# A streaming encoder layer on eight cores: one final scaling ahead of the fourth v statistic, and a new order in the last stage

## The chip, the cores and the metric

The kernel runs on the 8 cores of one Trainium2 chip, each with its own share of the batch and without talk between cores. The metric is the device time in microseconds of the slowest core. Shown are the median of three runs and one profiled execution.

## The reference

One inference step of a one-layer encoder. For each of 32 prompt sequences (2048 frames of 1024 channels) and 16 sample streams (16 frames each):

```python
h = rmsnorm(x, norm_g) * (1.0 + scale[:, None]) + shift[:, None]
z = h @ w_in                       # 7 column sections of 512: u v ga | q f i gb
v = layernorm(v, ln_v_g, ln_v_b)
...
a_out = u * sp.reshape(Bsz, L, A_WIDTH).astype(u.dtype) * jax.nn.silu(ga)   # sp: v mixed over 128 frames
...
o, S_fin = hgrn2_chunkwise(qf, kf, vf, log_f, S0, block)
b_out = rmsnorm(o, gnorm).reshape(Bsz, L, B_WIDTH) * jax.nn.silu(gb)
out = jnp.concatenate([a_out, b_out], axis=-1) @ w_out
x = x + gate[:, None] * out
y = rmsnorm(x, g_final) * (1.0 + scale_f[:, None]) + shift_f[:, None]
```

`hgrn2_chunkwise` is a linear recurrence: it keeps a 128x128 state for each of 4 heads, which decays and takes a new product with every block of frames. Besides y the outputs are the final states and the sample's normalised v.

## The kernel before, in words

Each core takes 4 prompt sequences and 2 sample streams. The work is cut into 17 groups: groups 0 to 15 (`NP` = 16) are 512 prompt frames each, four to a sequence, as four tiles of 128 rows; group 16 is the sample, 64 rows of which 32 are used. A software pipeline runs 16 stages (`pe_iter`, `act_iter`, `dve_iter`, `pool_iter`, one for each `it`) and then a tail written out by hand (`pe_tail` and so on). In stage `it`, group g = it is projected, p = it-1 is mixed, projected out and added to x, and q = it-2 is normalised for the last time and stored. In the tail g is the sample, p = 15, q = 14.

The order of work on each engine is fixed by hand. The engines are TensorE (PE), VectorE (DVE), ScalarE (ACT), GpSimd (POOL) and SyncE (SP), which issues nearly all DMAs, in order. They meet only at semaphores: an instruction waits for a count, and what stands behind it on its engine waits with it.

PE writes into eight PSUM banks in turn (`take`, line 288): a tile takes the next bank and waits until the reader of the tile that last had it is done. Four tiles of v open a stage (`pe_v`), each eight matmuls over HT, the transposed h; then four tiles of f, with two state products (`pe_ds`) after every second one, then q, gb, ga, u and i, with attention (`pe_att`), read-out (`pe_o`) and the output projection (`pe_out`) of group p between.

The layer norm of v goes through four engines. DVE takes statistics of each v tile (`dve_bn`: line 1024 into STATS, its aggregate at 1025 into MV). POOL makes variance + eps (LNV, line 1339) and its inverse root (RSV, line 1343) for all four tiles at once in `pool_rsv`. DVE makes -mean times root (NB, line 1033). ACT evicts the four v banks with it (VH, line 706), and only that frees them for the tiles that come eight later. For the sample, ACT evicts the one v bank twice (VH, then VHF at line 710), and the second one frees it.

The final norm of group q: ACT squares x and sums (line 661), POOL makes LN and the inverse root RST (`pool_rst2`, lines 1350 and 1353), DVE scales x by root and g_final ("fin", `dve_fin`, line 1059, one for each tile, 128x1024 in place), POOL adds the shift (`pool_y`, line 1361), SP stores it (`sp_y`). For group 15 roots are made tile by tile (`pool_rst2t`, lines 1460 and 1463), and DVE adds the shift of its last tile itself (`dve_yl`, line 1259).

The state: `dve_st` (line 1100) makes state n from state n-1 and the product in PSUM; `pool_sbf` (line 1380) decays state n-1 into bf16 for the read-out. Each waits for the other's step before. In the sample, `pool_so` (line 1387) decays the two final states, and SP stores them.

With a new sequence (stages 5, 9, 13) the gate rows change, and w_out times gate is made anew: eight products on DVE (`dve_wout`, line 1049), 128x1024 each, k = 0 to 7, spread over the stage. The gate rows come by a broadcast DMA into MIXB (line 1630), the w_out rows by DMA into four slots that the products free. These are the "gating" stages below, the others the "plain" ones.

The POOL order at a stage's start: `pool_rst2(q)`, `pool_rsv(g)`, three state decays, `pool_y(q, 0)`.

Of the kernel before, what the change touches and what calls it, by code (L numbers as in the profile page):

```python
# [11 lines left out]
NSEQ = 4  # L12
# [45 lines left out]
def build():  # L58
# [103 lines left out]
    def xr(p, t):  # L162

        return two(XS) if GR[p].smp else XL[t] if p == NP - 1 else two(X[:, t, :])
# [196 lines left out]
    def pe_v(pe, g, t):  # L361
        if live(g):
            if t < GR[g].NT:
                pe.wait_ge(d_ht[t].sem, d_ht[t].done(g))
            pe_tm(pe, g, "v", t, OV, s_v, (s_vf, 1) if GR[g].smp else (s_vh, s_vh.at(g, t)))
# [167 lines left out]
    def pe_tail(pe):  # L533

        g, p = NP, NP - 1
        pe_v(pe, g, 0)
        for h in range(4):
            pe_att(pe, p, h)
        pe_ds(pe, p, 0)
        for h in range(4):  # L540
            pe_fm(pe, g, "f", h, OF, s_f, (s_th, s_th.at(g, h)))
        pe_ds(pe, p, 2)
        for h in range(4):
            pe_fm(pe, g, "q", h, OQ, s_q, (s_qs, s_qs.at(g, h)))
        pe_ds(pe, p, 4)
        for h in range(4):
            pe_fm(pe, g, "gb", h, OGB, s_gb, (s_sgb, s_sgb.at(g, h)))
        pe_ds(pe, p, 6)
        pe_tm(pe, g, "i", 0, OI, s_i, (s_ib, s_ib.at(g, 0)))
        for h in range(4):  # L550
            pe_fm(pe, g, "ga", h, OGA, s_ga, (s_sg, s_sg.at(g, h)))
        for cg in range(4):
            pe_fm(pe, g, "u", cg, OU, s_u, (s_ug, s_ug.at(g, cg)))
            pe_sp(pe, g, cg)
        pe_o(pe, p, 0)
        pe_o(pe, p, 1)
        pe_out(pe, p, 0, "a")
        pe_out(pe, p, 1, "a")
        pe_ms(pe, p, 0)
        pe_ms(pe, p, 1)  # L560
        pe_o_done(p, 0)
        pe_o(pe, p, 2)
        pe_o(pe, p, 3)
        pe_out(pe, p, 2, "a")
        pe_ms(pe, p, 2)
        pe_ms(pe, p, 3)
        pe_o_done(p, 2)
        pe_out(pe, p, 3, "a")
        for h in range(4):
            pe_att(pe, g, h)  # L570
        for i in range(4):
            pe_out(pe, p, i, "b")
        pe_out_done(p)
        pe_o(pe, g, 0)
        pe_o(pe, g, 1)
        pe_out(pe, p, 4, "ab")
        pe_ms(pe, g, 0)
        pe_ms(pe, g, 1)
        pe_o_done(g, 0)
        pe_out(pe, p, 5, "ab")  # L580
        pe_o(pe, g, 2)
        pe_o(pe, g, 3)
        pe_out(pe, p, 6, "ab")
        pe_ms(pe, g, 2)
        pe_ms(pe, g, 3)
        pe_o_done(g, 2)
        pe_out(pe, p, 7, "ab")
        pe_ds(pe, g, 0)
        pe_out(pe, g, 0, "ab")
        pe_out(pe, g, 1, "ab")  # L590
# [264 lines left out]
    def act_tail(act):  # L855
        g, p, q = NP, NP - 1, NP - 2
        act_sq2(act, q, 0)
        act_vh(act, g)
        for h in range(4):
            act_f(act, g, h)  # L860
        for h in range(4):
            act_q(act, g, h)
        act_sq2(act, q, 1)
        for h in range(4):
            act_gb(act, g, h)
        act_ib(act, g, 0)
        act_wos(act, 0)
        act_sq2(act, q, 2)
        for h in range(4):
            act_ga(act, g, h)  # L870
        act_sq2(act, q, 3)
        act_wos(act, 1)
        for h in range(4):
            act_ln(act, g, h)
        act_osq(act, p, 0)
        act_osq(act, p, 1)
        for h in range(4):
            act_kk(act, g, h)
        act_rl(act, p, 0)
        act_rl(act, p, 1)  # L880
        act_re(act, p, 0)
        act_re(act, p, 1)
        act_osq(act, p, 2)
        act_osq(act, p, 3)
        act_e(act, g, 0)
        act_e(act, g, 1)
        act_rl(act, p, 2)
        act_rl(act, p, 3)
        act_re(act, p, 2)
        act_re(act, p, 3)  # L890
        act_e(act, g, 2)
        act_e(act, g, 3)
        for k in range(2, 5):
            act_wos(act, k)
        act_sq2(act, p, 0)
        act_sq2(act, p, 1)
        for h in (0, 2):
            act_osq(act, g, h)
            act_osq(act, g, h + 1)
            act_rl(act, g, h)  # L900
            act_rl(act, g, h + 1)
            act_re(act, g, h)
            act_re(act, g, h + 1)
            if h == 0:
                act_wos(act, 5)
        act_wos(act, 6)
        act_wos(act, 7)
        act_sq2(act, p, 2)
        act_sq2(act, p, 3)
        act_sq2(act, g, 0)  # L910
# [268 lines left out]
    def dve_iter(dve, it):  # L1179
        g, p, q = it, it - 1, it - 2  # L1180
        sq = it // 4 if it % 4 == 1 and it > 1 else -1
        dve_cast_w(dve, it, 1)
        for t in range(4):
            if t >= 2:
                dve_wout(dve, sq, t - 2)
            dve_bn(dve, g, t)
        dve_fin(dve, q, 0)
        dve_nb(dve, g)
        dve_cast_w(dve, it, 2)
        for n in range(4):  # L1190
            dve_st(dve, p, n)
            if n == 1:
                dve_fin(dve, q, 1)
                dve_wout(dve, sq, 2)
            if n == 3:
                dve_wout(dve, sq, 3)
                dve_fin(dve, q, 2)
        dve_cast_f(dve, it, 0)
        dve_xm(dve, g + 1, 0)
        dve_st(dve, p, 4)  # L1200
        dve_wout(dve, sq, 4)
        dve_h(dve, g + 1, 0)
        dve_cast_f(dve, it, 2)
        dve_st(dve, p, 5)
        dve_xm(dve, g + 1, 1)
        dve_cast_w(dve, it, 3)
        dve_st(dve, p, 6)
        dve_wout(dve, sq, 5)
        dve_h(dve, g + 1, 1)
        dve_cast_f(dve, it, 4)  # L1210
        dve_modr(dve, it, 0)
        dve_st(dve, p, 7)
        dve_att(dve, p, 0)
        dve_xm(dve, g + 1, 2)
        dve_cast_f(dve, it, 6)
        dve_att(dve, p, 1)
        dve_wout(dve, sq, 6)
        dve_att(dve, p, 2)
        dve_h(dve, g + 1, 2)
        dve_cast_f(dve, it, 8)  # L1220
        dve_cast_w(dve, it, 4)
        dve_att(dve, p, 3)
        dve_fin(dve, q, 3)
        dve_wout(dve, sq, 7)
        dve_modr(dve, it, 1)
        dve_cast_f(dve, it, 10)
        dve_modr(dve, it, 2)
        dve_vf(dve, g)
        dve_cast_w(dve, it, 5)
        dve_u(dve, g, 0)  # L1230
        dve_sp(dve, g, 0)
        dve_scan(dve, g, 0)
        dve_u(dve, g, 1)
        dve_sp(dve, g, 1)
        dve_cast_w(dve, it, 6)
        dve_u(dve, g, 2)
        dve_scan(dve, g, 1)
        dve_sp(dve, g, 2)
        dve_rn(dve, p, 0)
        dve_rn(dve, p, 1)  # L1240
        dve_u(dve, g, 3)
        dve_sp(dve, g, 3)
        dve_rn(dve, p, 2)
        dve_rn(dve, p, 3)
        for k in range(8):
            dve_wout(dve, 0 if it == 1 else -1, k)
        dve_xm(dve, g + 1, 3)
        dve_h(dve, g + 1, 3)
        dve_scan(dve, g, 2)
        for i in range(4):  # L1250
            dve_xr(dve, p, i)
        dve_scan(dve, g, 3)
        for i in range(4, 8):
            dve_xr(dve, p, i)
# [5 lines left out]

    def dve_tail(dve):
        g, p, q = NP, NP - 1, NP - 2
        dve_bn(dve, g, 0)
        dve_att(dve, p, 0)
        dve_att(dve, p, 1)
        dve_nb(dve, g)
        dve_att(dve, p, 2)
        dve_att(dve, p, 3)
        for n in range(8):
            dve_st(dve, p, n)  # L1270
        dve_u(dve, g, 0)
        dve_sp(dve, g, 0)
# [38 lines left out]
        dve_fin(dve, p, 3)  # L1311
        dve_yl(dve)
        dve_fin(dve, g, 0)

    def dve_program(dve):
        dve_prologue(dve)
# [147 lines left out]

    def pool_tail(pool):
        g, p, q = NP, NP - 1, NP - 2
        pool_rsv(pool, g)
        for n in range(8):
            pool_sbf(pool, p, n)
        pool_so(pool, p)  # L1470
        pool_rst2(pool, q)
# [14 lines left out]
        for t in range(3):  # L1486
            pool_rst2t(pool, p, t)
            pool_y(pool, p, t)
        pool_so(pool, g)
        pool_rst2t(pool, p, 3)  # L1490
        pool_rst2(pool, g)
        pool_y(pool, g, 0)

    def pool_program(pool):
        nc.gpsimd.memset(BM[:], 1.0)
# [108 lines left out]
    def sp_y(sp, q, t):  # L1604
        if not live(q):
            return
        if GR[q].smp:
            sp.wait_ge(s_y.sem, s_y.done(q))
            sp.dma_start(out=ys[0:16, :], in_=XS[0:16, :]).then_inc(d_ys.sem, 16)
            sp.dma_start(out=ys[16:32, :], in_=XS[32:48, :]).then_inc(d_ys.sem, 16)  # L1610
            return
# [40 lines left out]
    def sp_program(sp):  # L1652
# [117 lines left out]
        sp.dma_start(out=vso[16:32, :], in_=VHF[32:48, :]).then_inc(d_vso.sem, 16)  # L1770
        for t in range(3):
            sp_y(sp, NP - 1, t)
        sp.wait_ge(s_so.sem, NSEQ + 2)
        for i in range(2):
            sp.dma_start(out=sso[i].rearrange("h d v -> d h v"), in_=SSM[i]).then_inc(d_sso.sem, 16)
        sp_y(sp, NP - 1, 3)
        sp_y(sp, NP, 0)

        sp.wait_ge(d_sso.sem, 32)
# [76 lines left out]
```

## Time and profile before

| | us |
|---|---|
| median of 3 runs | 1344.6 (1344.12 to 1345.29) |
| the profiled execution | 1339.92 |
| its span, slowest core | 1338.3 |
| span over the cores | 1330.1 to 1338.3 |
| PE busy, core 0 | 1175.9 (88%) |
| DVE busy, core 0 | 995.0 (74%) |
| POOL busy, core 0 | 770.6 (58%) |
| ACT busy, core 0 | 734.1 (55%) |

The profile is of core 0, the slowest, unless a row names another core. A line of the timeline gives the start, the duration, the engine, the line of the kernel, the operation, the tile written and the tiles read, and in brackets how long the engine was idle before and what released it. In the windows the columns are: stretch, its length, busy time (and count) of PE, of its weight loads, of DVE, ACT and POOL, then the granted TensorE clock as a share of 2.4 GHz, the DMA share and GB/s.

### The profile page before, as it was taken

How to read it: one execution, taken by the hardware profiler on the slowest of the kernel's cores; microseconds unless marked ns; L12 is line 12 of the kernel's file. 1: busy time of each engine (PE TensorE's matmuls, PEld its weight loads, DVE VectorE, ACT ScalarE, POOL GpSimd, SP SyncE). 2: the span in 40 equal slices, each digit the busy share in tenths (PEclk: the TensorE clock that was granted, in tenths of full speed). 3: DMA queues.
4: the chain of work that ended last, by engine and by line, in shares of the span. 5: the costliest groups of instructions: out<-in, count | busy, mean ns of one | idle time of the engine just before them, and what ended most of it. 6: DMA issues, size and time to landing. Idle time of an engine off the chain costs nothing.

```text
span 1338.3 us, 21487 instructions; the slowest of 8 cores (1330.1 to 1338.3 us)
## 1 busy us (share of the span) xinstructions
PE 1175.9 (88%) x6786; PEld 549.4 (41%) x6786; DVE 995.0 (74%) x1460; ACT 734.1 (55%) x1261; POOL 770.6 (58%) x564
## 2 busy tenths in 40 slices
PE   2387866899999989999999999999999989999964
PEld 0133323344444434454545444444444444544431
DVE  1465547687878789777778798878778797877785
ACT  2135426356565746565665547474756556564662
POOL 0125403375848576665657575757576565756575
PEclk9589988899999999999999999999999999999976
DMA  9786584635351655244434636244426544433463
GB/s 288 250 251 192 158 252 140 193 119 130 103 149 69 159 168 194 71 155 114 142 95 150 199 101 182 87 115 138 127 82 194 174 173 96 142 68 127 95 203 123
DMA packets 161250, 199.64 MB, mean 149 GB/s; under 512 B 107306, under 2 KB 114474, under 8 KB 160116
## 3 DMA queue, kind: packets, MB, share of 16 engines
q1 hardware_dynamic: 160828, 197.16, 49.2%
q8 instruction: 59, 0.97, 0.3%
q10 hardware_dynamic: 312, 1.10, 0.2%
q14 instruction: 51, 0.42, 0.1%
HBM read 137.35 MB, written 35.45 MB: 129 GB/s over the span
## 4 chain that ended last, share of the span: by engine, by line
PE 37%; issue 21%; DVE 15%; POOL 14%; DMA 8%; ACT 3%; SPq 0%; POOLq 0%; DVEq 0%; ACTq 0%
PE bank L305 37%; POOL QD L1414 5%; POOL KI L1412 4%; DMA WOG<-w_ada 2%; DMA X<-w_adaf 2%; DVE ST L1100 2%; DVE MIXB L1149 2%; DVE E L1139 2%; DVE KT L1148 1%; POOL MIXA L1401 1%; DVE XU L1015 1%; POOL RST L1353 1%; DVE WOG L1049 1%; DVE XU L1007 1%; POOL RSV L1343 1%
## 5 line engine op out<-in xcount | busy, mean ns | idle before, releaser
L305 PE MATMUL bank<-HT,Win 128*128 128x512 bf16 (+1 forms) x2720 | 600.4, 373 | 39.0 <-ACT VH L706 25.6
L305 PEld LDWEIGHTS bank<-HT,Win 128*128 128x128 bf16 x2720 | 249.1, 99 | 323.6 <-issue 59.7
L305 PE MATMUL bank<-Win,HT 128*128 128x512 bf16 (+1 forms) x1048 | 242.5, 385 | 22.0 <-DMA HT<-XU 18.0
L1380 POOL TENSOR_TENSOR SBF<-ST,DEC 128x512 bf16<-128x512 f32 x124 | 205.4, 1661 | 56.2 <-DVE ST L1100 52.9
L1100 DVE SCALAR_TENSOR_TENSOR ST<-ST,DEC,bank 128x128 f32<-128x128 f32 x496 | 138.3, 338 | 35.8 <-PE bank L305 26.9
L1401 POOL TENSOR_TENSOR MIXA<-SG,KI 128x512 bf16<-128x512 f32 (+1 forms) x68 | 99.2, 1461 | 113.8 <-DVE KI L1120 113.8
L1361 POOL TENSOR_TENSOR X<-X,SHF 128x1024 f32<-128x1024 f32 x60 | 158.7, 2654 | 4.1 <-DVE X L1059 4.1
L305 PEld LDWEIGHTS bank<-Win,HT 128*128 128x128 bf16 (+1 forms) x1048 | 101.9, 99 | 140.6 <-issue 31.2
L1412 POOL TENSOR_TENSOR KI<-TH,EI 128x512 bf16<-128x512 f32 x64 | 89.1, 1392 | 108.8 <-ACT EI L752 105.5
L305 PE MATMUL bank<-WOG,MIXA 128*128 128x512 bf16 x512 | 128.6, 390 | 17.0 <-DVE WOG L1049 14.4
L1007 DVE SCALAR_TENSOR_TENSOR XU<-XU,RSTD,GB 128x1024 f32<-128x1024 f32 x64 | 120.7, 1886 | 7.7 <-DMA SHB<-modscr 5.9
L305 PE MATMUL bank<-WOG,MIXB 128*128 128x512 bf16 x512 | 126.4, 386 | 0.0
L1139 DVE TENSOR_TENSOR_SCAN E<-BM,EI 128x512 f32<-128x512 bf16 x64 | 94.7, 1481 | 6.5 <-ACT EI L737 6.5
L752 ACT ACTIVATE EI<-E 128x512 f32<-128x512 f32 (+1 forms) x68 | 41.2, 606 | 100.6 <-DVE E L1139 100.6
L1169 DVE TENSOR_TENSOR X<-bank,X 128x512 f32<-128x512 f32 x120 | 76.1, 677 | 23.6 <-PE bank L305 23.6
L1015 DVE TENSOR_TENSOR XU<-XU,SHB 128x1024 bf16<-128x1024 f32 x64 | 92.3, 1443 | 0.7
L670 ACT ACTIVATE TH<-bank 128x512 f32<-128x512 f32 (+1 forms) x68 | 39.2, 586 | 96.3 <-PE bank L305 96.3
L1414 POOL TENSOR_TENSOR QD<-Q,E 128x512 bf16<-128x512 f32 x64 | 88.1, 1377 | 0.0
L1059 DVE SCALAR_TENSOR_TENSOR X<-X,RST,GF 128x1024 f32<-128x1024 f32 x60 | 85.7, 1430 | 1.9 <-POOL RST L1353 1.9
L686 ACT ACTIVATE SGB<-bank 128x512 bf16<-128x512 f32 (+1 forms) x68 | 38.8, 574 | 86.4 <-PE bank L305 86.4
L1024 DVE BATCH_NORM_STATS2 STATS<-bank 128x6 f32<-128x512 f32 (+1 forms) x65 | 45.3, 697 | 53.2 <-PE bank L305 53.1
L305 PEld LDWEIGHTS bank<-WOG,MIXA 128*128 128x128 bf16 x512 | 50.6, 100 | 79.6 <-issue 22.9
(160 smaller groups left out, 1540.4 us busy)
## 6 DMA issues: line engine op xcount, KB each, us to landing
XU<-xp SPq DMA_DIRECT2D x63, 512.0 KB, 5.4
X<-xp SPq DMA_DIRECT2D x60, 512.0 KB, 6.0
yp<-X SPq DMA_DIRECT2D x60, 512.0 KB, 3.6
X<-w_ada SPq DMA_DIRECT2D x8, 1024.0 KB, 8.3
X<-w_adaf SPq DMA_DIRECT2D x8, 1024.0 KB, 7.5
SG<-w_out SPq DMA_DIRECT2D x14, 512.0 KB, 5.9
X<-w_in SPq DMA_DIRECT2D x6, 1024.0 KB, 14.7
WOG<-w_in SPq DMA_DIRECT2D x5, 1024.0 KB, 15.3
```

The costliest lines, as they stand in the source:

```text
L305: return nc.tensor.matmul(out, lhsT, rhs, start=start, stop=True, skip_group_check=True)
L1007: nc.vector.scalar_tensor_tensor(v, v, RSTD[:TS, t:t + 1], two(GB[:TS, :]), ALU.mult, ALU.mult)._wait_ge(s_rstd.sem, s_rstd.at(g, t // 3)) ...
L1015: nc.vector.tensor_tensor(two(hx(t)[:TS]), xu(g, t)[:TS], two(SHB[:TS, :]), ALU.add)._wait_ge(s_xm.sem, s_xm.at(g, t)).then_inc(s_h.sem, 1)
L1059: nc.vector.scalar_tensor_tensor(xr(q, t), xr(q, t), RST2[:TS, t:t + 1], GFS if GR[q].smp else two(GF[:]), ALU.mult, ALU.mult)._wait_ge(s_ ...
L1100: i = nc.vector.scalar_tensor_tensor(ST[n % 2][:, h, :], S[:, h, :], dec[:, h:h + 1], b[:, h, :], ALU.mult, ALU.add)
L1139: nc.vector.tensor_tensor_scan(ev(E, g, h)[:, 0:T], (BMS if c.smp else BM)[:, 0:T], ev(EI, g, h)[:, 0:T], 0.0, ALU.mult, ALU.add)._wait_ge ...
L1169: nc.vector.tensor_tensor(xh, b[:TS, 0:512], xh, ALU.add)._wait_ge(s_out.sem, s_out.at(p, i)).then_inc(s_xr.sem, 1)
L1361: nc.gpsimd.tensor_tensor(xr(q, t), xr(q, t), SHFS if GR[q].smp else two(SHF[:]), ALU.add)._wait_ge(s_fin.sem, s_fin.at(q, t)).then_inc(s_ ...
L1380: nc.gpsimd.tensor_tensor(SBF[:, n, :, :], S[:], dec.unsqueeze(2).broadcast_to([128, 4, 128]), ALU.mult).then_inc(s_sbf.sem, 1)
L1401: nc.gpsimd.tensor_tensor(MIXA[:, g % 2, cg, 0:T], SG[:, cg, 0:T], SPb[:, cg % 2, GR[g].so:GR[g].so + T], ALU.mult)._wait_ge(s_spb.sem, s_ ...
L1412: nc.gpsimd.tensor_tensor(kiv(g)[:, h, 0:T], TH[:, h, 0:T], ev(EI, g, h)[:, 0:T], ALU.mult)._wait_ge(s_ei.sem, s_ei.at(g, h)).then_inc(s_k ...
L1414: nc.gpsimd.tensor_tensor(qdv(g)[:, h, 0:T], Q[:, h, 0:T], ev(E, g, h)[:, 0:T], ALU.mult)._wait_ge(s_ee.sem, s_ee.at(g, h)).then_inc(s_qd. ...
```

## The change

In the stages, the first fin of group q goes from behind the fourth v statistic to ahead of it, and the first two products of the gating stages follow it: product 0 ahead of the fourth statistic, product 1 behind it.

In the tail, PE does the sample's v behind attention, the first two state products and the f tiles; ACT evicts f ahead of v; DVE masks all four attention tiles and does the first state update ahead of the sample's statistic, and a second one ahead of NB; POOL does the first state decay ahead of the sample's root. At the end, POOL makes the last prompt root and the sample's root ahead of the two sample-state decays, DVE does the sample's shift in POOL's place, and SP stores the last prompt tile ahead of the sample states.

```diff
--- before.py
+++ after.py
@@ -533,12 +533,12 @@
     def pe_tail(pe):
 
         g, p = NP, NP - 1
-        pe_v(pe, g, 0)
         for h in range(4):
             pe_att(pe, p, h)
         pe_ds(pe, p, 0)
         for h in range(4):
             pe_fm(pe, g, "f", h, OF, s_f, (s_th, s_th.at(g, h)))
+        pe_v(pe, g, 0)
         pe_ds(pe, p, 2)
         for h in range(4):
             pe_fm(pe, g, "q", h, OQ, s_q, (s_qs, s_qs.at(g, h)))
@@ -855,9 +855,9 @@
     def act_tail(act):
         g, p, q = NP, NP - 1, NP - 2
         act_sq2(act, q, 0)
+        for h in range(4):
+            act_f(act, g, h)
         act_vh(act, g)
-        for h in range(4):
-            act_f(act, g, h)
         for h in range(4):
             act_q(act, g, h)
         act_sq2(act, q, 1)
@@ -1181,10 +1181,11 @@
         sq = it // 4 if it % 4 == 1 and it > 1 else -1
         dve_cast_w(dve, it, 1)
         for t in range(4):
-            if t >= 2:
-                dve_wout(dve, sq, t - 2)
+            if t == 3:
+                dve_fin(dve, q, 0)
+                dve_wout(dve, sq, 0)
             dve_bn(dve, g, t)
-        dve_fin(dve, q, 0)
+        dve_wout(dve, sq, 1)
         dve_nb(dve, g)
         dve_cast_w(dve, it, 2)
         for n in range(4):
@@ -1260,13 +1261,13 @@
 
     def dve_tail(dve):
         g, p, q = NP, NP - 1, NP - 2
+        for h in range(4):
+            dve_att(dve, p, h)
+        dve_st(dve, p, 0)
         dve_bn(dve, g, 0)
-        dve_att(dve, p, 0)
-        dve_att(dve, p, 1)
+        dve_st(dve, p, 1)
         dve_nb(dve, g)
-        dve_att(dve, p, 2)
-        dve_att(dve, p, 3)
-        for n in range(8):
+        for n in range(2, 8):
             dve_st(dve, p, n)
         dve_u(dve, g, 0)
         dve_sp(dve, g, 0)
@@ -1311,6 +1312,8 @@
         dve_fin(dve, p, 3)
         dve_yl(dve)
         dve_fin(dve, g, 0)
+        dve.wait_ge(d_shf.sem, 16 * NSEQ + 32)
+        nc.vector.tensor_tensor(xr(g, 0), xr(g, 0), SHFS, ALU.add)._wait_ge(s_fin.sem, s_fin.at(g, 0)).then_inc(s_yd.sem, 1)
 
     def dve_program(dve):
         dve_prologue(dve)
@@ -1464,8 +1467,9 @@
 
     def pool_tail(pool):
         g, p, q = NP, NP - 1, NP - 2
+        pool_sbf(pool, p, 0)
         pool_rsv(pool, g)
-        for n in range(8):
+        for n in range(1, 8):
             pool_sbf(pool, p, n)
         pool_so(pool, p)
         pool_rst2(pool, q)
@@ -1486,10 +1490,9 @@
         for t in range(3):
             pool_rst2t(pool, p, t)
             pool_y(pool, p, t)
-        pool_so(pool, g)
         pool_rst2t(pool, p, 3)
         pool_rst2(pool, g)
-        pool_y(pool, g, 0)
+        pool_so(pool, g)
 
     def pool_program(pool):
         nc.gpsimd.memset(BM[:], 1.0)
@@ -1605,7 +1608,7 @@
         if not live(q):
             return
         if GR[q].smp:
-            sp.wait_ge(s_y.sem, s_y.done(q))
+            sp.wait_ge(s_yd.sem, 2)
             sp.dma_start(out=ys[0:16, :], in_=XS[0:16, :]).then_inc(d_ys.sem, 16)
             sp.dma_start(out=ys[16:32, :], in_=XS[32:48, :]).then_inc(d_ys.sem, 16)
             return
@@ -1770,10 +1773,10 @@
         sp.dma_start(out=vso[16:32, :], in_=VHF[32:48, :]).then_inc(d_vso.sem, 16)
         for t in range(3):
             sp_y(sp, NP - 1, t)
+        sp_y(sp, NP - 1, 3)
         sp.wait_ge(s_so.sem, NSEQ + 2)
         for i in range(2):
             sp.dma_start(out=sso[i].rearrange("h d v -> d h v"), in_=SSM[i]).then_inc(d_sso.sem, 16)
-        sp_y(sp, NP - 1, 3)
         sp_y(sp, NP, 0)
 
         sp.wait_ge(d_sso.sem, 32)
```

## Rows read from the trace of the kernel before

**Rows 1.** Spans and granted clock of the cores.

```profile
core 0: 1338.3 us, clock 0.955
...
core 2: 1336.0 us, clock 0.969
core 3: 1336.1 us, clock 0.962
```

**Rows 2.** Waits of PE, core 0: us in total, times, longest us.

```profile
PE bank L305 <- ACT VH L706: 25.6, 14, 3.1
```

**Rows 3.** Busy time by engine in plain stage 10, core 0; PEclk after POOL.

```profile
832.50:902.69 70.19, 68.59 (x406) 32.72 (x404) 55.69 (x85) 43.12 (x75) 45.66 (x32) 1.00 0.40 112
```

**Rows 4.** Timeline of stage 10, core 0: start us, us, engine [idle before].

```profile
834.83 1.02 POOL L1353 TENSOR_TENSOR RST<-LN,NHALF 128x4 f32<-128x4 f32 x1
...
837.75 0.70 DVE L1024 BATCH_NORM_STATS2 STATS<-bank 128x6 f32<-128x512 f32 x1 [0.81 <-PE bank L305]
...
838.59 1.26 DVE L1059 SCALAR_TENSOR_TENSOR X<-X,RST,GF 128x1024 f32<-128x1024 f32 x1
838.76 1.15 POOL L1339 TENSOR_SCALAR LNV<-MV 128x4 f32<-128x4 f32 x1 [2.91 <-DVE MV L1025]
...
841.03 1.00 DVE L1033 SCALAR_TENSOR_TENSOR NB<-MV,RSV 128x4 f32<-128x4 f32 x1 [1.18 <-POOL RSV L1343]
...
842.98 3.61 PE L305 MATMUL bank<-HT,Win 128*128 128x512 bf16 x16 [1.48 <-ACT VH L706]
```

**Rows 5.** Timeline of stage 1, core 0, which has no fin.

```profile
143.55 0.19 POOL L1339 TENSOR_SCALAR LNV<-MV 128x4 f32<-128x4 f32 x1 [5.52 <-DVE MV L1025]
```

**Rows 6.** Timeline of gating stage 5, core 0.

```profile
470.25 1.23 DVE L1049 TENSOR_TENSOR WOG<-SG,MIXB 128x1024 bf16<-128x1024 f32 x1 [1.47 <-DMA MIXB<-modscr]
...
476.61 0.16 DVE L1033 SCALAR_TENSOR_TENSOR NB<-MV,RSV 128x4 f32<-128x4 f32 x1 [1.18 <-POOL RSV L1343]
...
477.73 4.44 PE L305 MATMUL bank<-HT,Win 128*128 128x512 bf16 x12 [2.66 <-ACT VH L706]
```

**Rows 7.** Timeline of gating stage 5, core 2.

```profile
477.43 1.89 PE L305 MATMUL bank<-HT,Win 128*128 128x512 bf16 x8 [1.22 <-ACT VH L706]
```

**Rows 8.** Timeline of the tail's end, core 0.

```profile
1323.96 2.99 POOL L1387 TENSOR_TENSOR XU<-XU,DEC 128x512 f32<-128x512 f32 x2
...
1325.37 0.68 DVE L1167 TENSOR_TENSOR XU<-XU 64x512 f32<-64x512 f32 x1
...
1329.21 1.22 DVE L1259 TENSOR_TENSOR Win<-Win,SHF 128x1024 f32<-128x1024 f32 x1
1329.33 1.51 POOL L1353 TENSOR_TENSOR RST<-LN,NHALF 64x1 f32<-64x1 f32 x1
...
1332.23 2.33 POOL L1361 TENSOR_TENSOR XU<-XU,Win 64x1024 f32<-64x1024 f32 x1 [1.39 <-DVE XU L1059]
```

**Rows 9.** Busy time by engine in gating stage 5, core 2; columns as above.

```profile
467.29:543.38 76.09, 68.65 (x397) 32.69 (x404) 66.89 (x91) 43.02 (x75) 49.65 (x32) 1.00 0.59 168
```

**Rows 10.** A stretch of stage 15 by engine, core 2 and then core 3.

```profile
1192.00:1207.00 15.00, 12.41 (x63) 5.26 (x63) 9.96 (x22) 6.56 (x11) 11.41 (x11) 0.89 0.12 44
...
1192.00:1207.00 15.00, 12.63 (x72) 5.63 (x71) 10.88 (x24) 6.45 (x11) 10.34 (x11) 1.00 0.13 32
```

**Rows 11.** Busy time by engine in gating stages 5 and 9, core 0.

```profile
466.15:544.04 77.89, 71.08 (x405) 33.09 (x404) 67.16 (x90) 43.13 (x75) 48.82 (x32) 0.98 0.53 166
754.62:832.58 77.96, 69.40 (x405) 32.66 (x404) 66.89 (x91) 43.03 (x75) 49.61 (x32) 1.00 0.56 166
```

**Rows 12.** Timeline of the tail's start, core 0: v, third state update.

```profile
1260.70 1.91 PE L305 MATMUL bank<-Win,HT 128*64 128x512 bf16 x8
...
1269.31 1.12 DVE L1100 SCALAR_TENSOR_TENSOR ST<-ST,DEC,bank 128x128 f32<-128x128 f32 x4 [0.24 <-PE bank L305]
```

**Rows 13.** Timeline of stage 15, core 0: a fin beside two state decays.

```profile
1209.19 3.40 DVE L1059 SCALAR_TENSOR_TENSOR X<-X,RST,GF 128x1024 f32<-128x1024 f32 x1
1209.48 2.03 POOL L1380 TENSOR_TENSOR SBF<-ST,DEC 128x512 bf16<-128x512 f32 x2
```

More of the change, by code:

```diff
@@ L857, in act_tail @@
         act_sq2(act, q, 0)
-        act_vh(act, g)
         for h in range(4):
             act_f(act, g, h)
+        act_vh(act, g)
         for h in range(4):
```

## The prediction

> **What bounds the kernel now.** I read the cores first: core 0 is the slowest of eight with 1338.3 us, while core 3 has 1336.1 [rows 1]. The execution that left this profile took 1339.92 us, 1.6 more than its span; the median of the runs shown is 1344.6, 4.7 above it. I take differences from the profile and subtract them from 1344.6. About 2.7 us (0.2%) is what a measurement of this kernel can tell from no change.
>
> The waits of TensorE (PE) come next: the costliest releaser is VH, ScalarE's eviction of the four v banks, 25.6 us over 14 stages, 3.1 at most [rows 2]. A plain stage of 70.19 us shows PE busy for 68.59 at granted clock 1.00, while VectorE (DVE) is busy for 55.69 and GpSimd (POOL) for 45.67 [rows 3]. So 1.6 us is free, and the timeline shows where 1.48 of it goes: PE, after two f tiles, waits at 842.98 for the first v bank [rows 4]. The reader should see the chain in front: fourth statistic 837.75 on DVE, its aggregate, variance LNV on POOL at 838.76, root RSV, NB on DVE at 841.03, VH on ScalarE, PE. The final scaling (fin) runs at 838.59 beside that chain, and LNV takes 1.15 us there; in stage 1, where no fin exists, the same LNV takes 0.19 [rows 4, 5].
>
> **The plain stages (11 of them: 2 to 15 without 5, 9, 13).** The fin goes ahead of the fourth statistic. DVE is idle for 0.81 us before that statistic, so from 836.94 on [rows 4]. The fin needs RST, which ends at 834.83+1.02 = 835.85: it is ready 1.1 us early. It takes 1.26, 0.45 more than the hole; two instruction seams (one begins some 0.08 before the last one ends) give 0.15 back. The statistic comes 0.30 later (bound 0.45). LNV then has DVE idle beside it: 0.19 instead of 1.15, so 0.96 back. RSV and NB keep their durations. Net 0.96-0.30 = 0.65 earlier (0.5 with the other bound), and PE's wait falls from 1.48 to 0.83. Eleven times: **7.2 us** (5.5 to 7.3). Nothing loses its cover: NB waited for RSV even with the fin in front of it, and the shift on POOL that reads the fin is queued behind three state decays. Next late is VH still, by 0.83.
>
> Here the Trainium skill has a rule, "SBUF — State Buffer", section "Who interferes with whom": a VectorE instruction with two SBUF inputs and a GpSimd instruction that reads SBUF exclude each other, and the later one waits out the earlier. By that rule, with which the LNV rows agree, the next part costs a core like core 2 2.4 us, since a product with two SBUF inputs is put beside LNV; without it, nothing.
>
> **The three stages that gate w_out anew (5, 9, 13).** Today the order is statistic 2, product 0, statistic 3, product 1, statistic 4, fin; it becomes 1, 2, 3, fin, product 0, 4, product 1. Product 0 needs the broadcast gate rows. On core 0 they came late: DVE idled 1.47 us and began at 470.25, and PE waited 2.66 at VH; core 2 had them in time and waited 1.22 [rows 6, 7]. The new order hides the late rows: counted from the stage's first statistic at 466.15, fin ends at 5.55, past 470.25-466.15 = 4.10. Against a plain stage after the change, product 0 (1.23 less a seam) puts the fourth statistic back by 1.14; product 1, 1.21 long, blocks LNV as the fin does now, another 0.89; NB takes 0.16 instead of 1.00 here [rows 6], 0.84 back. PE's wait: 0.83+1.14+0.89-0.84 = 2.02 on every core. That product 1 blocks LNV is read from the nearest row, the last shift: DVE's tensor-tensor add of 1.22 stretched POOL's root to 1.51 [rows 8]. If it did not, LNV would be 0.9 earlier each time; I take the block.
>
> So core 0 gains 2.66-2.02 = 0.64, about 1.06 from its wait of 3.1 [rows 2] and again 0.65: 2.4 in all. A core like core 2 loses 0.8 three times, **2.4**. VectorE is the tighter engine in these stages (66.89 us busy of 76.09 on core 2 [rows 9]), but all of its work after NB moves with NB, so I let the shift through whole. SyncE's loads of the fifth and sixth w_out rows, and the x load queued between them, wait on products 0 and 1, up to 1.4 later; no row prices that: nothing at best, 4.2 in all at worst. I take nothing, as their readers stand behind VH and several state updates.
>
> **The clock.** In stage 15 PE waits longest of the plain stages. There core 2 shows 0.89 over 15 us, 1.2 GHz for part of it, where core 3 shows 1.00 [rows 10]; the 0.11 lost are 1.7 us. Core 0's gating stages 5 and 9 read 0.98 and 1.00 [rows 11]. Stages with waits of 1.48 [rows 3, 4] or 1.22 [rows 7, 9] stand at 1.00. With stage 15's wait 0.65 shorter, I expect core 2's 1.7 back; core 3 never lost them.
>
> **The tail, start.** PE does the four attention tiles first and DVE masks them at once, so the first state update starts some 2.6 us earlier than today. But v, which starts at 1260.70 and takes 1.91 [rows 12], now runs behind attention, one state product and four f tiles, about 3.2 us by the same timeline: it ends near 1265.8. Its statistic stands on DVE ahead of the second update, its root on POOL ahead of the second decay. Statistic and aggregate take 0.9, LNV and RSV 0.9, the decay 1.0, seams 0.2: the third update starts near 1268.9 instead of 1269.31 [rows 12]. **0.4 us** is what the chain keeps. Bounds: a loss of 0.6 if PE runs at 1.2 GHz here, a gain of 1.1 if v finds its bank early. VHF comes later, behind the f evictions that now fill ScalarE's wait; if they did not, q would slip by VHF's 0.8, which the updates hide.
>
> **The tail, end.** With the two sample-state decays gone from POOL's path (2.99 us from 1323.96), root 3 is ready when DVE ends its last add, 1325.37+0.68 = 1326.05 [rows 8]. Fin and DVE shift end at 1327.3 and 1328.6; the sample's square on ScalarE is done by 1327.3, its root waits out that shift, takes 0.6 and ends near 1329.25, against 1329.33+1.51 = 1330.84 now. Then the decays start on POOL at once, ahead of the sample's fin. The row for that: a fin with two POOL decays (2.03 together) beside it took 3.40 [rows 13]. So fin ends at 1329.25+3.3 = 1332.5, the DVE add (1.22 like the shift) at 1333.8, against 1332.23+2.33 = 1334.56 for POOL's add: **0.8 us**. Without the collision fin and add would end at 1331.8, a gain of 2.8; that is the upper bound; the lower is a loss of 0.5, one store's issue, since the sample-state stores now go out just before ys on the same queue. I take 0.8, because the decays stand next on POOL behind the very root that the fin waits for.
>
> The Trainium skill, "Perfetto Trace Analysis", section "Optimizing Scalar/DVE Operations", warns that moving work between GpSimd and VectorE might not help since they share a port. By that warning the end gains about 0.8, by engine times alone 2.8.
>
> **Sum.** Core 0: 7.2+2.4+0.4+0.8 = 10.8, and some of its clock. Core 2: 7.2-2.4+1.7+0.4+0.8 = 7.7. Core 3, without the clock term: 7.2-2.4+0.4+0.8 = 6.0 if its gate rows were all early, more if some were late. From 1338.3, 1336.0 and 1336.1 [rows 1] this leaves 1327.5, 1328.3 and at most 1330.1: the slowest core falls by 8.2 to 9. I say 8.6: **1336.0 us**.
>
> **Rivals.** (a) *The gating stages give more back*: a wait of 2.02 lies between 1.48, which kept the clock, and stage 15's, which on core 2 lost it. The two stages of core 0 at 0.98 and 1.00 last 77.89 and 77.96 though the second waited 0.4 longer [rows 2, 6, 11], so a fall there costs about 0.4; three of them 1.2, the loads up to 4.2, and no tail gain: 8.6-1.2-1.2-2 is about 4: 1340.5. Chance 0.16.
> (b) *More*: the product does not block LNV (2.7 more) or the end does not collide (2 more): 1332.5. Chance 0.13.
> (c) *The wait only moves*: another supplier of PE (attention masks, state banks) was late by just less than VH and takes over, so plain stages keep 70.19: what is left is within 1 us of 1344.6. Against it: 68.59+1.48 leave 0.1 us for any other wait [rows 3, 4], and the masks move with NB. Chance 0.06.
> (d) *Slower*: fin now waits for RST with the fourth statistic behind it. Where RST ends more than 1.1 us later than at present, the statistic is put back; from about 1.75 later on the stage is longer than before. At 2.5 late each plain stage loses some 0.75, eleven 8: 1353. Against it: RST is fed by PE's own last tiles, so it moves with the stage, and its 1.1 us of lead is as steady as the 70.19. Chance 0.05.
> My forecast has 0.60. Range 1331.0 to 1341.5: it takes in (a) and (b) and leaves out (c), (d) and the far bounds. Faster by over 0.2%: the forecast, (b) and most of (a), 0.86; within 0.2%: 0.09; slower: 0.05.
>
> **What would show it.** Plain stages of about 69.55 us with PE's wait at VH near 0.83 and LNV at 0.19; in gating stages a wait near 2.0 on all cores, DVE's wait for the gate rows gone; stage 15 at full clock on core 2; at the end a fin of over 3 us beside two decays. I am wrong if LNV stays near 1.1, if a new releaser follows VH on PE, or if the gating stages exceed 78 us.

## The result and the profile after

The median fell from 1344.6 to 1333.1 us (4 runs, 1332.04 to 1334.41); the ratio is 0.9918, 95% interval 0.9897 to 0.9938, so faster by 8 to 14 us. The profiled execution took 1334.41 us, 5.5 less than that of before. Both come from the slowest of eight cores, and much of the difference between cores is made ahead of the changed part: the first v statistic of stage 2 stands anywhere from 251.3 to 258.8 us after the start here (250.5 to 257.8 before). So I count each core from that statistic to its end. Core 0 had 1338.30-255.56 = 1082.74 and has 1330.56-258.02 = 1072.54; the other cores 1078.2 to 1079.7, now 1071.6 to 1074.0. The mean over the cores falls by 7.0 (1079.5 to 1072.5).

Cores (span, clock), to set against [rows 1]; core 5 is now the slowest:

```profile
core 0: 1330.6 us, clock 0.954
...
core 2: 1330.5 us, clock 0.969
core 3: 1324.1 us, clock 0.962
...
core 5: 1332.8 us, clock 0.970
```

PE's wait for VH on core 0 (us in total, times, longest), 25.6 before [rows 2]:

```profile
PE bank L305 <- ACT VH L706: 16.1, 14, 2.0
```

Windows of core 0: plain stage 10, gating stages 5 and 9, to set against [rows 3, 11] (columns as there):

```profile
829.78:899.29 69.51, 68.59 (x405) 32.73 (x404) 55.84 (x85) 42.99 (x75) 45.37 (x32) 1.00 0.41 113
466.56:543.44 76.88, 69.39 (x405) 32.71 (x404) 66.91 (x90) 43.04 (x75) 49.57 (x32) 1.00 0.54 168
752.36:829.78 77.42, 71.09 (x405) 33.09 (x404) 66.52 (x91) 43.26 (x75) 48.90 (x32) 0.98 0.54 167
```

The plain stage has lost 0.68 with the same PE work: 68.59 busy in both. Gating stage 5 has lost 1.01, and its clock, 0.98 before, is whole. Stage 9 stood at 1.00 before and reads 0.98 now: it is 0.54 shorter than it was, and as much longer than stage 5.

Timeline of plain stage 10, core 0, to set against [rows 4]:

```profile
832.04 1.02 POOL L1356 TENSOR_TENSOR RST<-LN,NHALF 128x4 f32<-128x4 f32 x1
...
834.06 1.27 DVE L1059 SCALAR_TENSOR_TENSOR X<-X,RST,GF 128x1024 f32<-128x1024 f32 x1
...
835.25 0.69 DVE L1024 BATCH_NORM_STATS2 STATS<-bank 128x6 f32<-128x512 f32 x1
...
836.24 0.19 POOL L1342 TENSOR_SCALAR LNV<-MV 128x4 f32<-128x4 f32 x1 [3.18 <-DVE MV L1025]
836.52 1.01 POOL L1346 TENSOR_TENSOR RSV<-LNV,NHALF 128x4 f32<-128x4 f32 x1
837.49 1.04 POOL L1383 TENSOR_TENSOR SBF<-ST,DEC 128x512 bf16<-128x512 f32 x1
837.56 0.99 DVE L1033 SCALAR_TENSOR_TENSOR NB<-MV,RSV 128x4 f32<-128x4 f32 x1 [1.41 <-POOL RSV L1346]
...
839.51 0.81 PE L305 MATMUL bank<-HT,Win 128*128 128x512 bf16 x3 [0.81 <-ACT VH L706]
```

RST is done 1.0 ahead of the fin, the fin fills DVE's hole, and LNV takes 0.19 where it took 1.15. NB still takes 0.99 beside a state decay on POOL that began 0.07 before it: that is the next price in this chain.

Gating stage 5, core 0, to set against [rows 6]:

```profile
470.85 1.26 DVE L1059 SCALAR_TENSOR_TENSOR X<-X,RST,GF 128x1024 f32<-128x1024 f32 x1
...
472.03 1.22 DVE L1049 TENSOR_TENSOR WOG<-SG,MIXB 128x1024 bf16<-128x1024 f32 x1
...
473.17 0.69 DVE L1024 BATCH_NORM_STATS2 STATS<-bank 128x6 f32<-128x512 f32 x1
...
473.99 1.21 DVE L1049 TENSOR_TENSOR WOG<-SG,MIXB 128x1024 bf16<-128x1024 f32 x1
474.16 1.09 POOL L1342 TENSOR_SCALAR LNV<-MV 128x4 f32<-128x4 f32 x1 [4.30 <-DVE MV L1025]
...
476.37 0.16 DVE L1033 SCALAR_TENSOR_TENSOR NB<-MV,RSV 128x4 f32<-128x4 f32 x1 [1.18 <-POOL RSV L1346]
...
477.49 0.81 PE L305 MATMUL bank<-HT,Win 128*128 128x512 bf16 x3 [2.00 <-ACT VH L706]
```

No wait for gate rows is left ahead of product 0, and product 1 stretches LNV to 1.09. All eight cores show this in stages 5, 9 and 13, with a wait of 2.00 to 2.01. Their periods are 76.9 where the clock stays whole and 77.25 to 78.50 in the eleven of 24 that read 0.98.

The first 15 us of stage 15 on core 2, to set against [rows 10]: the clock stays at 1.00, and PE is busy for 13.25 of the 15 us, where it was busy for 12.41.

```profile
1188.50:1203.50 15.00, 13.25 (x80) 5.82 (x79) 11.51 (x24) 6.62 (x12) 10.10 (x10) 1.00 0.15 46
```

From stage 15's first statistic to its last residual add all cores now take 69.4 us; before, two took 70.05 and six 71.5 to 71.75. Five of eight cores still take 71.6 to 71.75 in each of the two experiments that leave the stages as they were (2 and 3).

The tail I count from that last residual add, which ends at 1254.17 on core 0. Its start:

```profile
1259.77 0.55 POOL L1346 TENSOR_TENSOR RSV<-LNV,NHALF 64x1 f32<-64x1 f32 x1
1260.29 2.03 POOL L1383 TENSOR_TENSOR SBF<-ST,DEC 128x512 bf16<-128x512 f32 x2
1260.56 1.77 DVE L1033 SCALAR_TENSOR_TENSOR NB<-MV,RSV 64x1 f32<-64x1 f32 x1
1260.79 1.09 PE L305 MATMUL bank<-HT,Win 128*128 128x64 bf16 x32 [1.99 <-DVE ST L1100]
1262.27 1.10 DVE L1100 SCALAR_TENSOR_TENSOR ST<-ST,DEC,bank 128x128 f32<-128x128 f32 x4
```

The third state update (last line) begins 8.10 after that add; before it was 7.8. NB, an instruction of 0.16, took 1.77 behind two decays. The tail's end, to set against [rows 8]:

```profile
1320.60 1.22 DVE L1260 TENSOR_TENSOR Win<-Win,SHF 128x1024 f32<-128x1024 f32 x1
1320.64 1.23 POOL L1353 TENSOR_SCALAR LN<-SS 64x1 f32<-64x1 f32 x1 [2.09 <-DVE Win L1059]
1321.95 0.54 POOL L1356 TENSOR_TENSOR RST<-LN,NHALF 64x1 f32<-64x1 f32 x1
1322.47 2.03 POOL L1390 TENSOR_TENSOR XU<-XU,DEC 128x512 f32<-128x512 f32 x2
1322.53 3.05 DVE L1059 SCALAR_TENSOR_TENSOR XU<-XU,RST,Win 64x1024 f32<-64x1024 f32 x1 [0.71 <-POOL RST L1356]
1325.61 1.22 DVE L1316 TENSOR_TENSOR XU<-XU,Win 64x1024 f32<-64x1024 f32 x1
```

The last fin waits out both decays. Over the cores the tail went from 76.95 to 76.12 us in the mean.

### The profile page after: what moved, and what is told of

It reads as the page before. It is cut to its first block, busy times and chain, and to the rows that moved or that the text cites. A ratio compares the mean times of both kernels' runs of the same rounds, so it can differ in the third digit from the quotient of the medians.

```text
span 1332.8 us, 21487 instructions; the slowest of 8 cores (1323.6 to 1332.8 us)
## 1 busy us (share of the span) xinstructions
PE 1174.1 (88%) x6786; PEld 549.7 (41%) x6786; DVE 1001.1 (75%) x1461; ACT 733.5 (55%) x1261; POOL 761.9 (57%) x563
## 4 chain that ended last, share of the span: by engine, by line
PE 35%; issue 22%; DVE 17%; POOL 16%; DMA 7%; ACT 2%; SPq 0%; DVEq 0%; POOLq 0%; ACTq 0%
PE bank L305 35%; POOL QD L1417 6%; POOL KI L1415 4%; DMA WOG<-w_ada 2%; DVE ST L1100 2%; DVE MIXB L1149 2%; DMA X<-w_adaf 2%; DVE E L1139 2%; DVE KT L1148 2%; POOL MIXA L1404 1%; DVE XU L1015 1%; DVE WOG L1049 1%; DVE XU L1007 1%; POOL RSV L1346 1%; POOL RST L1356 1%
## 5 line engine op out<-in xcount | busy, mean ns | idle before, releaser
L305 PE MATMUL bank<-Win,HT 128*128 128x512 bf16 (+1 forms) x1048 | 247.2, 390 | 21.1 <-DMA HT<-XU 17.3
L1383 POOL TENSOR_TENSOR SBF<-ST,DEC 128x512 bf16<-128x512 f32 x124 | 200.2, 1619 | 55.4 <-DVE ST L1100 52.1
L1007 DVE SCALAR_TENSOR_TENSOR XU<-XU,RSTD,GB 128x1024 f32<-128x1024 f32 x64 | 123.9, 1936 | 15.4 <-POOL RSTD L1335 8.6
```

Of the source, the lines that this page charges most:

```text
L305: return nc.tensor.matmul(out, lhsT, rhs, start=start, stop=True, skip_group_check=True)
L1007: nc.vector.scalar_tensor_tensor(v, v, RSTD[:TS, t:t + 1], two(GB[:TS, :]), ALU.mult, ALU.mult)._wait_ge(s_rstd.sem, s_rstd.at(g, t // 3)) ...
L1383: nc.gpsimd.tensor_tensor(SBF[:, n, :, :], S[:], dec.unsqueeze(2).broadcast_to([128, 4, 128]), ALU.mult).then_inc(s_sbf.sem, 1)
```

## The experiments

Runs with no ratio beside them are one profiled execution; they are read from plain stages, in which the cores agree within hundredths, and from the mean tail of the eight cores (within a core's 1 us or so), not from the total.

**1. The new stages alone** (the kernel before with the `dve_iter` hunk of the change).

> The kernel before with the new order of VectorE's work in the stages only; the tail is the old one. Theory (VectorE's final scaling shares the memory port with POOL's small LNV, and the new order takes it away): plain stages of 69.5 to 69.6 us with TensorE's wait at VH at 0.80 to 0.83 and LNV at 0.19, stage 15 without a fall of the clock, and from the last residual add of stage 15 to the end the same 76.3 to 77.3 us as before. The time falls by nearly all that the whole change gives, 6 to 11 us. Rival (the tail carries a third or more of the gain): a fall of at most two thirds of what the changed kernel shows.

1335.3 us, ratio 0.9927 (0.9899 to 0.9955). Plain stages 69.53, wait 0.81; stage 15 69.38; the tail's mean 76.94, as before. From stage 2 on the cores take 1073.6 in the mean, 5.9 less than before, where the whole change takes off 7.0: most of it lies in the stages. By the medians it is 9.6 of 11.5 us, but the intervals (6 to 14 and 8 to 14) are too wide to tell that share from the whole.

**2. The tail's start alone** (the `pe_tail`, `act_tail` hunks, the first of `dve_tail`, and the early decay in `pool_tail`).

> The kernel before with the new order at the tail's start only. Prediction on record: 0.4 us gained. Theory after reading the changed kernel's trace: a small loss, 0 to 0.7 us, the third state update about 8.1 us behind stage 15's last residual add instead of 7.8, because the sample's NB waits out two state decays on POOL (1.8 instead of 0.2 us). Rival (the late start came from stage 15's new order, not from the tail's): third state update 7.4 us behind that residual add, and a gain of 0.4.

Ratio 0.9999 (0.9980 to 1.0018). The tail took 77.16 to 78.04, mean 77.62: 0.67 more than before. NB took 1.78 behind two decays of 2.03. The reordered start loses.

**3. The tail's end alone** (the last hunk of `dve_tail`, POOL's order behind the roots, the two hunks of SyncE).

> The kernel before with the new order at the tail's end only. Theory: the last fin runs beside two decays and takes 3.0 to 3.4 us, and the kernel gains 0.8 to 1.4 us from the last residual add of stage 15 to the end. Rival (engine times alone): fin of 1.3 us and a gain of 2.8. Rival (the end is set by the stores): no gain.

Ratio 0.9999 (0.9977 to 1.0022), but the tail's mean is 75.76, 1.2 less, with a fin of 3.05. In the total this is lost in the spread of the cores. The two parts together, +0.67-1.19 = -0.52, come near the -0.83 of the whole change.

**4. The gating stages in their old order.**

```diff
-            if t == 3:
+            if sq < 0 and t == 3:
                 dve_fin(dve, q, 0)
-                dve_wout(dve, sq, 0)
+            if sq >= 0 and t >= 2:
+                dve_wout(dve, sq, t - 2)
             dve_bn(dve, g, t)
-        dve_wout(dve, sq, 1)
+        if sq >= 0:
+            dve_fin(dve, q, 0)
         dve_nb(dve, g)
```

> The changed kernel with the three gating stages (5, 9, 13) in the old order: product 0 ahead of the third statistic, product 1 ahead of the fourth, final scaling behind it. Theory: in these stages cores with early gate rows wait 1.2 to 1.5 us at VH and have a period of 76.1 to 76.5 us, cores with late rows wait 2.7 to 3.1 and have 77.9; with the new order all stand at 2.0 and 76.9 to 77.4. So the slowest core gains nothing or loses up to 2, the others gain 1.5 to 2.4 in all. Rival (the order of the gating stages is indifferent, their length is set by VectorE): periods of 76.9 on all cores.

1334.8 us, ratio 0.9926 (0.9901 to 0.9951), no different from the whole change. Two windows of stage 5, core 0 with early and core 3 with late gate rows, and core 3's product 0:

```profile
466.66:542.82 76.16, 69.40 (x405) 32.70 (x404) 67.65 (x91) 43.05 (x75) 49.68 (x32) 1.00 0.55 167
...
466.77:544.68 77.91, 69.39 (x405) 32.69 (x404) 67.69 (x90) 43.03 (x75) 49.24 (x32) 1.00 0.55 165
...
471.19 1.23 DVE L1049 TENSOR_TENSOR WOG<-SG,MIXB 128x1024 bf16<-128x1024 f32 x1 [1.78 <-DMA MIXB<-modscr]
```

Six cores take 1069.4 to 1070.3 from stage 2 on, 2 to 3 less than with the new order; the two with late rows take 1075.8 and 1076.6, and they are the slowest of the kernel (1334.0 and 1333.4, the others 1320.8 to 1327.5). The new order makes most cores slower and the slowest ones faster, and the metric is the slowest. Over the runs: the mean over cores is 1326.3 with a slowest core 6.6 above it; with the new order 1327.5 and 4.0.

**5. Fin behind NB in the plain stages.**

```diff
-            if t == 3:
+            if sq >= 0 and t == 3:
                 dve_fin(dve, q, 0)
                 dve_wout(dve, sq, 0)
...
         dve_nb(dve, g)
+        if sq < 0:
+            dve_fin(dve, q, 0)
```

> The changed kernel with the first final scaling of the plain stages behind NB, so that VectorE has neither fin nor product beside LNV and no fin ahead of the fourth statistic. Theory (LNV is stretched because VectorE's large instruction holds the port; the order ahead of the statistic only costs 0.30): TensorE's wait at VH 0.45 to 0.55, LNV 0.19, plain stages of 69.2 us. Rival (what counts is that fin is done early, since state updates and shift follow it): plain stages of 69.5 or more though the wait at VH is shorter, as another wait takes its place.

Both theories had half. LNV takes 0.19 and the wait at VH 0.52 to 0.53 in the plain stages (in stage 15 it is 1.42, 0.28 less too): the large DVE instruction beside LNV was the cost, and the fin ahead of the statistic costs 0.28. But of the ten plain stages that another stage follows, seven are 70.45 to 70.50 us long (stages 4, 8 and 12 take 69.7). PE's waits in plain stage 10, core 2, and the middle of that stage:

```profile
PE bank L305 <- DVE SG L1108: 0.8, 1, 0.8
PE bank L305 <- ACT VH L706: 0.5, 1, 0.5
PE bank L305 <- DVE KI L1120: 0.3, 1, 0.3
...
870.81 1.28 POOL L1406 TENSOR_TENSOR MIXA<-SG,KI 128x512 bf16<-128x512 f32 x1
870.95 2.21 DVE L1139 TENSOR_TENSOR_SCAN E<-BM,EI 128x512 f32<-128x512 bf16 x1 [0.64 <-ACT EI L737]
```

With the change as made, the VH line (0.8) is the only one. DVE is not late when it comes to the middle of the stage: its first u product (SG) starts 37.75 after the first statistic, in the changed kernel 38.03. But there POOL's product for the mixing now starts 0.14 ahead of DVE's scan, which takes 2.21 where it took 1.23, and the second u product starts at 41.87 instead of 40.48. In stages 4, 8 and 12 the scan still comes first. So the rival's time came, but the trace does not bear out its reason, that fin has to be done early; experiments 9 and 12 take up the order of these two.

**6. Two decays ahead of the sample's root** (tail).

```diff
-        pool_sbf(pool, p, 0)
+        for n in range(2):
+            pool_sbf(pool, p, n)
         pool_rsv(pool, g)
-        for n in range(1, 8):
+        for n in range(2, 8):
```

> The changed kernel; in the tail POOL makes the second state decay too ahead of the sample's root. Theory (NB took 1.77 us there because two decays in a row on POOL were ahead of it): NB 0.16, third state update 6.5 to 7.3 us behind stage 15's last residual add instead of 8.1, f and q tiles that much earlier. Rival (the third update waits for TensorE, whose first state product stood 0.85 us for the transposed keys, not for NB): no change of the third update's place by more than 0.3.

The tail's mean falls from 76.12 to 74.64. On core 0:

```profile
1251.53 0.55 POOL L1346 TENSOR_TENSOR RSV<-LNV,NHALF 64x1 f32<-64x1 f32 x1
1252.32 0.14 DVE L1033 SCALAR_TENSOR_TENSOR NB<-MV,RSV 64x1 f32<-64x1 f32 x1
...
1252.65 1.12 DVE L1100 SCALAR_TENSOR_TENSOR ST<-ST,DEC,bank 128x128 f32<-128x128 f32 x4 [0.18 <-DVE ST L1100]
```

RSV ends as early as before, NB takes 0.14, and the third update begins 6.72 after the residual add. The loss at the tail's start was this collision.

**7. The sample's two decays on ScalarE** (eight copies scaled by the decay, in place of POOL's two).

```diff
+    def act_so(act, g):
+        for n in range(2):
...
+            for h in range(4):
+                i = nc.scalar.activation(SSM[n][:, h, :], SSM[n][:, h, :], AF.Copy, scale=DEC[:, g % 2, n, h:h + 1])
+            i.then_inc(s_so.sem, 1)
...
-        pool_so(pool, g)
```

> The changed kernel with the two final state decays of the sample taken from POOL and made by ScalarE, as eight scaled copies ahead of its last squares. Theory (the last fin takes 3.05 us because two POOL decays stand beside it): last fin 1.27 us, the end 1.6 to 2.0 us earlier, counted from the last residual add of stage 15; that is the 2.8 of the prediction's upper bound less what the eight copies put on ScalarE. Rival (the end is set by the stores or by ScalarE's last squares): fin of 1.27 but an end that moves by less than 0.5.

```profile
1323.31 0.54 POOL L1366 TENSOR_TENSOR RST<-LN,NHALF 64x1 f32<-64x1 f32 x1
...
1323.88 1.28 DVE L1069 SCALAR_TENSOR_TENSOR XU<-XU,RST,Win 64x1024 f32<-64x1024 f32 x1 [0.71 <-POOL RST L1366]
1325.19 1.22 DVE L1326 TENSOR_TENSOR XU<-XU,Win 64x1024 f32<-64x1024 f32 x1
```

The fin takes 1.28, and the tail's mean is 74.44, 1.7 less. Neither the stores nor ScalarE took the gain.

**8. Both early products behind NB** in the gating stages.

```diff
                 dve_fin(dve, q, 0)
-                dve_wout(dve, sq, 0)
             dve_bn(dve, g, t)
-        dve_wout(dve, sq, 1)
         dve_nb(dve, g)
+        dve_wout(dve, sq, 0)
+        dve_wout(dve, sq, 1)
```

> The changed kernel with products 0 and 1 of the gating stages both behind NB. Theory (a product ahead of the fourth statistic costs 1.14 and one beside LNV 0.89 of TensorE's wait, and VectorE's total work does not bound the stage): wait at VH in stages 5, 9 and 13 at 0 to 0.85 instead of 2.00, period 74.9 to 75.8 instead of 76.9, the same on all cores, no fall of the clock. Rival (VectorE or the w_out loads bound these stages, so the products have to be done early): the period stays at 76.5 or more, with later waits on TensorE for banks that VectorE frees.

The wait at VH is gone on all cores, and the stages are longer: 77.2 to 77.5. PE's costliest wait in stage 5 of core 2:

```profile
PE bank L305 <- DVE ST L1100: 5.2, 3, 2.4
```

With the new order as made, the waits for ST are 3.1 there and VH's 2.0. The products now stand ahead of the state updates, and the 2.0 comes back there as 2.1. The rival holds.

**9. POOL's first decay ahead of the roots**, in all stages.

```diff
+        pool_sbf(pool, p, 0)
         pool_rst2(pool, q)
         pool_rsv(pool, g)
...
-        for n in range(3):
+        for n in range(1, 3):
             pool_sbf(pool, p, n)
```

> The changed kernel; in every stage POOL makes the first state decay (or the clearing that stands for it) ahead of the roots of the final norm, in time in which it waits for ScalarE's squares, instead of right behind the v root. Theory (in the plain stages NB takes 1.00 instead of 0.16 us because that decay has the port; the remaining wait of 0.81 at VH is this): NB 0.16, TensorE's wait at VH near 0, plain stages 68.7 to 68.9 us instead of 69.52, gating stages unchanged at 76.9. Rival (another supplier of TensorE is next, as in the run with fin behind NB): the wait at VH goes and a wait for VectorE's products or keys takes its place, plain stages 69.2 or more.

NB takes 0.16 and the wait at VH is nil in all plain stages but stage 6 (0.35), yet seven of the ten are 69.9 long (stages 4, 8 and 12 take 69.1 to 69.2). Stage 15 gains 1.72 to its last residual add. In plain stages the gain is lost in mid-stage, stage 10, core 2:

```profile
864.34 1.28 POOL L1404 TENSOR_TENSOR MIXA<-SG,KI 128x512 bf16<-128x512 f32 x1
864.49 2.21 DVE L1139 TENSOR_TENSOR_SCAN E<-BM,EI 128x512 f32<-128x512 bf16 x1 [0.61 <-ACT EI L737]
866.62 0.66 DVE L1108 TENSOR_TENSOR SG<-bank,SG 128x512 f32<-128x512 f32 x1
```

and the same place in the changed kernel:

```profile
868.99 1.23 DVE L1139 TENSOR_TENSOR_SCAN E<-BM,EI 128x512 f32<-128x512 bf16 x1
869.11 2.18 POOL L1404 TENSOR_TENSOR MIXA<-SG,KI 128x512 bf16<-128x512 f32 x1 [0.22 <-DVE KI L1120]
870.12 0.67 DVE L1108 TENSOR_TENSOR SG<-bank,SG 128x512 f32<-128x512 f32 x1
```

There the scan came first and POOL waited; here POOL comes 0.15 ahead, the scan takes 2.21, and the second u product starts 41.29 after the stage's first statistic instead of 40.48. In stages 4, 8 and 12 the scan stays first.

**10. Fin ahead of the third statistic** in the gating stages.

```diff
-            if t == 3:
+            if t == (2 if sq >= 0 else 3):
                 dve_fin(dve, q, 0)
+            if t == 3:
                 dve_wout(dve, sq, 0)
```

> The changed kernel; in the gating stages fin stands ahead of the third statistic, so that it fills the hole between the second and the third, product 0 ahead of the fourth, product 1 behind it. Theory (the new order costs early cores 0.8 per gating stage because two holes of VectorE stay empty): fourth statistic 5.8 to 6.0 us behind the first instead of 6.6, wait at VH 1.1 to 1.4 instead of 2.0, period 76.1 to 76.3 on cores whose gate rows land within 4.7 us, up to 0.3 longer on others. Rival (VectorE's total work sets these stages): period of 76.7 or more.

A miss: periods and waits as in the changed kernel (76.9, 2.01 to 2.04). RST ends 3.3 after the first statistic; I had taken its start, 2.2, for its end. The fin waited for it and put the third statistic back by 1.1.

**11. What helped, together** (the decay of experiment 9 in stages 4, 8, 12 and 15 alone, with experiments 6 and 7).

> The changed kernel with what helped, put together: POOL's first state decay ahead of the roots in stages 4, 8, 12 and 15 alone (where the run with it in all stages showed 69.1 instead of 69.5 us, and 67.7 instead of 69.4 from stage 15's first statistic to its last residual add), the second state decay of the tail ahead of the sample's root, the sample's two final decays on ScalarE. Theory (the four gains lie in different places and add up): 1.2 + 1.7 + 1.5 + 1.7 = 6 us less than the changed kernel on each core from stage 2 to the end, some 1066 to 1067 us there, and 1326 to 1329 us in all. Rival (the tail's two gains overlap, as the wait moves to the same store): 4 to 5 us, 1328 to 1331.

1328.4 us, ratio to the kernel before 0.988 (0.984 to 0.992). From stage 2 on the cores take 1066.5 in the mean, 6.0 less than the changed kernel; the tail 73.13, 3.0 less. The gains add up.

**12. The decay first in all stages, POOL's product held behind the scan.**

```diff
-        first = 1 if it in (4, 8, 12, 15) else 0
+        first = 1
...
+        if it > 1:
+            pool.wait_ge(s_e.sem, s_e.at(g, 0))
         pool_mixa(pool, g, 0)
```

> The kernel of the run before it, but with the first state decay ahead of the roots in all stages, and with POOL's first product of the mixing held until VectorE's first scan is done. Theory (in the run with the early decay the gain at VH was lost in the middle of the stage, where POOL's product came 0.15 ahead of VectorE's scan instead of 0.1 behind it and so put the scan and the second u product back by 0.8): second u product within 0.2 of its place in the changed kernel, waits of TensorE behind it at most 0.5, plain stages of 69.1 to 69.4 us instead of 69.9, and 1323 to 1328 us in all. Rival (the middle of the stage is bound by something else that is late by as much): plain stages of 69.7 or more, and a time above that of the run before it.

Plain stages take 69.1 (4, 8 and 12: 69.3); the scan is back to its length in stage 10 of core 2:

```profile
858.50 1.23 DVE L1149 TENSOR_TENSOR_SCAN E<-BM,EI 128x512 f32<-128x512 bf16 x1 [0.62 <-ACT EI L737]
859.64 0.67 DVE L1118 TENSOR_TENSOR SG<-bank,SG 128x512 f32<-128x512 f32 x1
859.99 2.51 POOL L1414 TENSOR_TENSOR MIXA<-SG,KI 128x512 bf16<-128x512 f32 x2 [1.59 <-DVE E L1149]
```

The added wait makes the stage 0.8 shorter, which shows what the order of those two instructions cost; in stages 4, 8 and 12, where the scan was first already, it costs 0.2. 1327.8 us, ratio 0.9872 (0.9831 to 0.9912): better than the kernel before and, by its mean from stage 2 on (1064.8 against 1072.5), than the changed one; from experiment 11 the totals do not tell it apart. Its slowest core took 78.7 in each gating stage, most others 77.0 to 77.6.

## Why the prediction came out as it did

- **Plain stages**: as forecast, step by step (69.51 for 69.55, wait 0.81 for 0.83, LNV 0.19); on core 0 the eleven give 7.1 for 7.2. Stage 6 alone has a wait of 1.16, 0.35 more: its fin began 0.35 later, and the profile does not name what it waited for.
- **Gating stages**: the wait of 2.02 came out at 2.00, by the price that the last shift's row gave: the product with two SBUF inputs does stretch LNV, to 1.09. Rule and row agree ("SBUF — State Buffer", "Who interferes with whom", of the Trainium skill). So this half of rival (b) falls, and the last fin, 3.05 beside two decays, takes the other. Core 0 gained 2.72 (2.4 forecast); core 2 lost 3.32 (2.4). About 1.0 of that is two stages at clock 0.98, 77.43 each where others have 76.90: the mechanism of rival (a) did come, at 0.35 to 0.5 where it had 0.4 (and 1.6 in stage 13 of core 5), but not the rest of that rival.
- **Clock in stage 15**: core 2 gained 2.36 between first statistic and last residual add; 1.7 and 0.65 were forecast.
- **Tail, start**: the step that failed. A gain of 0.4 was forecast with 0.6 as the worst loss, and experiment 2 shows a loss of 0.67. The sum held statistic, root and one decay, but not NB itself, which stands on DVE ahead of the third update; two decays went ahead of it on the port.
- **Tail, end**: mis-sized a little: a fin of 3.05, not 3.3, and a gain of 1.2 instead of 0.8. Experiment 7 gives the rest of the upper bound, 2.8: 1.2 and 1.7 more without the collision. The two misses in the tail nearly cancel, 1.2 forecast and 0.8 measured, which is luck.
- **Core by core** the sum comes within 1.1 us: from the first statistic of stage 2 on, core 0 gained 10.2 (10.8 forecast), core 2 6.6 (7.7) and core 3 6.4 (6.0, "more if some were late").
- **The slowest core**: "the slowest core falls by 8.2 to 9" is where the 2.9 us between the 1336.0 forecast and the 1333.1 measured lie, in the main: the sum had no term for how far the slowest core stands from the others. The mean over the cores fell by 8.6 (1336.1 in 25 runs of the kernel before, 1327.5 in 4 runs after); that this is the very figure of the forecast is chance, as the two profiles alone give 7.0 from stage 2 on. But the slowest core stood 7.1 above that mean, and 4.0 after; in the one profile that I worked from it stood only 4.0 above. Late gate rows, which cost a core up to 5 us from stage 2 on (1084 against 1079 in the old gating stages of experiments 2 and 3), no longer count; experiment 4 brings them and the spread (6.6) back. Over the runs of each kernel the slowest core stands 6.4 to 7.8 above the mean with the old gating order (before, experiments 2, 3 and 4) and 4.0 to 5.8 with the new one (after, experiments 1, 11 and 12). What makes the rows late on one core and not on another, and what spreads the cores ahead of stage 2, wasn't tried.
- **Rival (c)** did not come here, but experiments 5, 8 and 9 met it each time the wait at VH was shortened further: with the middle of the plain stage mended too (experiment 12) 0.4 of the last 0.8 came through, and PE then waits 0.28 for DVE's KI. **Rival (d)** did not come: RST led the fin by 1.0.

## What to carry to other kernels

When two engines share a port, ask for each small instruction on the critical chain which large one of the other engine starts just ahead of it; moving the large one into a hole that its engine has anyway wins most of its length. Then look for where both engines meet next, because a gain of 0.3 or 0.8 us at the front can flip an order 30 us later and be lost there (experiments 5 and 9). With many cores, read the slowest over several runs: an order that costs most cores 2 to 3 us is no loss if it takes a chance wait from the few that set the time.

## What the runs showed that I had not expected

By the starts that the profile records, an instruction can wait out work on the other engine that starts after it. In stage 15 of the changed kernel, core 0, NB began at 1192.57 beside a clearing on POOL (1192.49, 0.94 long) and took 1.88, to the end of the decay that only began at 1193.40. With no decay behind the clearing (experiment 9), NB took 0.16 beside it. In the tail, too, DVE let two POOL instructions in a row go first: 1.77 for NB and 3.05 for a fin of 1.28.
